# Block two without the products of ones by identity ahead of each norm's turn

## The edit

`WARM` goes from 12 to 0, so the loop in `keep_warm` has no rounds and its calls emit nothing. All else stays.

```diff
@@ -120,7 +120,7 @@
 PAIRS = NH // 2
 VALUE_BANK = 2
 MODS = 12
-WARM = 12
+WARM = 0
 ROW_LOADS = 9
```

## What the kernel has to compute

```python
def second_block(x, c, ...):
    c_act = jax.nn.silu(c)
    for l in range(DEPTH):                      # DEPTH = 2
        mod = (c_act @ ada_w[l] + ada_b[l])[:, None, :]
        sh1, sc1, g1, sh2, sc2, g2, sh3, sc3, g3 = jnp.split(mod, N_MOD, axis=-1)
        h = rmsnorm(x, norm_pre[l, 0]) * (1.0 + sc1) + sh1
        y = swiglu(h, ffn_w_gate[l, 0], ffn_w_up[l, 0], ffn_w_down[l, 0])
        x = x + 0.5 * g1 * rmsnorm(y, norm_post[l, 0])
        h = rmsnorm(x, norm_pre[l, 1]) * (1.0 + sc2) + sh2
        y = hybrid_mixer(h, mix_w_in[l], mix_b_in[l], mix_w_out[l], attn_sinks[l],
                         group_gain[l], rel_bias)
        x = x + g2 * rmsnorm(y, norm_post[l, 1])
        h = rmsnorm(x, norm_pre[l, 2]) * (1.0 + sc3) + sh3
        y = swiglu(h, ffn_w_gate[l, 1], ffn_w_up[l, 1], ffn_w_down[l, 1])
        x = x + 0.5 * g3 * rmsnorm(y, norm_post[l, 2])
    return x
```

## Baseline

| | |
|---|---|
| median of 3 runs | 2214.6 us (2212.84 to 2214.78) |
| profiled execution | 2215.34 us, span 2213.6 us |
| TensorE busy | 2091.5 us, 94% of the span |
| VectorE busy | 1579.5 us, 71% |
| ScalarE busy | 1027.9 us, 46% |
| mean granted clock of TensorE | 0.975 |
| chain that ended last, by engine | PE 70%, DVE 18%, issue 4%, DMA 3%, ACT 3% |

### One profiled run, no edit

One profiled execution on the slowest core, in us unless ns is written; L12 is line 12 of the kernel. 1 busy time (PEld: TensorE's weight loads), 2 busy tenths in 40 slices (PEclk: granted clock), 3 DMA queues, 4 the chain that ended last, 5 costly groups with the idle time before them and its releaser, 6 DMA issues.

```text
span 2213.6 us, 30959 instructions
## 1 busy us (share of the span) xinstructions
PE 2091.5 (94%) x11747; PEld 1803.3 (81%) x11747; DVE 1579.5 (71%) x2120; ACT 1027.9 (46%) x1485; POOL 61.7 (3%) x113
## 2 busy tenths in 40 slices
PE   3899899999799899999899999989999999999999
PEld 2788788888688788888799977689989998868998
DVE  5798699998698699999688843475567886136555
ACT  0111587787102477787543332344454334235444
POOL 0010000000010000000000001100000000010000
PEclk8999799999899899999999999999999999999999
DMA  8958598896668678988579951376475996306740
GB/s 288 313 175 304 241 361 338 338 370 235 216 225 302 278 282 338 377 337 323 184 283 335 330 172 39 120 266 231 166 252 179 337 335 202 107 1 234 258 136 20
DMA packets 252319, 543.80 MB, mean 246 GB/s; under 512 B 14338, under 2 KB 172572, under 8 KB 227612
## 3 DMA queue, kind: packets, MB, share of 16 engines
q1 hardware_dynamic: 252156, 542.03, 67.5%
q10 hardware_dynamic: 32, 0.02, 0.0%
HBM read 540.94 MB, written 1.07 MB: 245 GB/s over the span
## 4 chain that ended last, share of the span: by engine, by line
PE 70%; DVE 18%; issue 4%; DMA 3%; ACT 3%; SPq 1%; DVEq 0%; POOL 0%; ACTq 0%
PE ps L636 12%; PE ps L694 8%; DVE acc L1714 7%; PE ps L667 5%; PE ps L669 5%; PE ps L668 5%; PE ps L740 5%; PE ps L742 5%; PE ps L741 5%; DVE arena L1834 3%; DVE wsp L1753 3%; PE ps L780 2%; PE ps L782 2%; PE ps L781 2%; DVE ring_lo L1988 2%
## 5 line engine op out<-in xcount | busy, mean ns | idle before, releaser
L1988 DVE TENSOR_TENSOR ring_lo<-ring,wsg 128x1024 fp32r<-128x1024 f32 x384 | 459.7, 1223 | 45.7 <-ACT wsg L1388 38.8
L1753 DVE TENSOR_TENSOR wsp<-ring,wsp 128x1024 fp32r<-128x1024 f32 x264 | 321.5, 1223 | 195.3 <-ACT wsp L1340 188.6
L1388 ACT ACTIVATE wsg<-ring 128x1024 fp32r<-128x1024 f32 x384 | 405.8, 1059 | 82.3 <-PE ps L742 54.7
L1340 ACT ACTIVATE wsp<-ring 128x1024 fp32r<-128x1024 f32 x264 | 277.9, 1057 | 345.3 <-PE ps L669 249.6
L667 PE MATMUL ps<-hsp,wsp 128*128 128x256 f32 x1408 | 402.5, 286 | 13.2 <-DVE silu L1762 7.3
L668 PE MATMUL ps<-hsp,wsp 128*128 128x256 f32 x1408 | 399.6, 284 | 0.0
L669 PE MATMUL ps<-hsp,wsp 128*128 128x256 f32 x1408 | 399.4, 284 | 0.0
L636 PE MATMUL ps<-arena,ring 128*128 128x256 f32 (+1 forms) x1760 | 380.9, 383 | 3.9 <-PE ps L636 3.1
L636 PEld LDWEIGHTS ps<-arena,ring 128*128 128x128 f32 (+1 forms) x1760 | 318.3, 185 | 59.5 <-issue 7.1
L667 PEld LDWEIGHTS ps<-hsp,wsp 128*128 128x128 f32 x1408 | 271.2, 193 | 17.3 <-DVE silu L1762 8.1
L668 PEld LDWEIGHTS ps<-hsp,wsp 128*128 128x128 f32 x1408 | 271.4, 193 | 0.8
(11 more groups left out here) (246 smaller groups left out, 2216.6 us busy)
## 6 DMA issues: line engine op xcount, KB each, us to landing
ring<-in_w_expert_gate_dram SPq DMA_DIRECT2D x64, 1024.0 KB, 6.9
ring<-in_w_expert_up_dram SPq DMA_DIRECT2D x64, 1024.0 KB, 9.0
ring<-in_w_expert_down_dram SPq DMA_DIRECT2D x64, 1024.0 KB, 5.0
ring<-in_ada_w_dram SPq DMA_DIRECT2D x48, 1152.0 KB, 8.0
ring<-in_ffn_w_gate_dram SPq DMA_DIRECT2D x44, 1024.0 KB, 11.2
ring<-in_ffn_w_up_dram SPq DMA_DIRECT2D x44, 1024.0 KB, 13.7
ring<-in_ffn_w_down_dram SPq DMA_DIRECT2D x44, 1024.0 KB, 5.0
ring<-in_w_ada_dram SPq DMA_DIRECT2D x32, 1152.0 KB, 11.7
```

What stands on the lines that cost most here:

```text
L1388: act_(high_piece(n % HIGHS, j), piece(EXPERT_1[e], j), ACT.Identity).then_inc(S.whi, 1)
L1753: v_.tensor_tensor(split_part(at % SPLITS, 1, n), piece(unit, n), split_part(at % SPLITS, 0, n, F32), ALU.subtract).then_inc(S.wlo, 1)
L1988: v_.tensor_tensor(low_piece(EXPERT_1[e], j), piece(EXPERT_1[e], j), high_piece(n % HIGHS, j, F32), ALU.subtract).then_inc(S.wlo, 1)
```

## On the chip

The kernel needs nearly the same time, 0.36% more.

| | before | after |
|---|---|---|
| median | 2214.69 us (2212.84 to 2215.28, 6 runs) | 2221.99 us (2220.07 to 2225.96, 6 runs) |
| ratio | | 1.0036, 95% interval 1.0023 to 1.0048 |
| profiled execution | 2215.34 us, span 2213.6 us | 2220.07 us, span 2218.3 us |
| instructions | 30959 | 30673 |
| TensorE busy | 2091.5 us | 2080.4 us |

The kernel is slower by 7.3 us, with less work on TensorE. A second measurement gave 2220.14 us against 2214.61, ratio 1.0026 (1.0017 to 1.0036).

A forecast was written before the change was run, and what follows sets the result against it. The prediction put `turn_x` on the chain of waits at six norms, slowed by a lower clock: 3 x 2.5 + 2 x 2.9 = 13 us, some taken off, giving 2226.0 us, range 2217.0 to 2231.0.

The forecast's parts named there:

- Main cause: Six norm waits in block two: products lie off the path; without them longer idle lowers TensorE's clock and slows `turn_x`.
- The path: At the norms: the products delay no `turn_x`, while `turn_x` is on the chain, 2.96 us at full clock, 5.50 at half.
- The mis-sized term: `turn_x` at half clock: 2.5 us at three feed-forward norms, 2.9 us at two attention norms, 13 us in all.
- The 2 us taken off the sum: Some deducted from the 13 us, as the clock may not be low for all of `turn_x` at every place.
- The measure behind that term: Idle left before `turn_x`: 2.48 us kept it fast, 3.18 us did not; without products even the shortest is 3.4 us.
- The way to the other side: Clock falls at only one or two norms, shortest waits being just above 3.18 us: 2217 us; chance within 0.2% 0.15.

## Afterwards

### Why the prediction was right in its direction and high in its size

**Main cause: right.** The products were off the path, and leaving them out cost time because the granted clock of TensorE fell with the longer idle, so that `turn_x`, the products with the diagonal that end each norm's wait, ran partly at 1.2 GHz. The six `turn_x` took 25.96 us together before and 32.96 us after, 7.0 us more, and the kernel takes 7.3 us more (2214.69 to 2221.99). The clock was 0.53 in the slowest of them (6.73 us) and 1.00 in the one that did not change (3.84 us). With every wait filled with such products all six took 3.84 us, and the kernel took 2211.18 us: 10.8 us less than with none, for 9.9 us less in `turn_x`, and 3.3 us less than before. The nearness of 7.0 and 7.3 us is in part luck, as the spans of the two traces differ by 4.7 us only: the clock fell outside `turn_x` too, at other places in each trace.

**That a late `turn_x` is enough for the loss: shown within the noise.** With the waits filled and 1.7 us of products put behind each wait at full clock, the kernel took 2219.47 us, 8.3 us more than with the waits filled alone, for 9.4 us put in. That nothing else was in play is not shown. In the trace after the change the last 24 products ahead of the fourth norm's wait took 7.32 us, before 5.73; but with every wait filled they took 7.32 us too, so leaving the products out is not needed for it.

**The path: right at five norms, not at the third.** It was argued that the products delay no `turn_x` and that `turn_x` is on the chain of waits. Without them the waits are as long as before (3.94 us at the fourth norm, 3.95 before), and there its first 24 records stand in the chain with 5.50 us instead of 2.96. At the third norm the chain before ran through a transfer of feed-forward weights of 13.68 us and not through `turn_x`, which the prediction had not looked at. A longer `turn_x` need not pass whole to the end there: with the products put back ahead of the attention alone it took 5.26 us in place of 3.84, and from its start to that of the fourth 211.47 us passed, 211.89 before.

**The mis-sized term: 2.5 to 2.9 us at each of five norms, 13 us in all.** This took all of `turn_x` at half clock at every norm that was still fast. Counted as the prediction did, by the first 24 records ahead of a feed-forward stage and all 32 ahead of the attention, the traces have +1.34, +1.45, +2.28, +2.54 and 0 us: only the fourth was slow nearly throughout (0.53), in the second the clock was 0.70, and the fifth stayed at 1.00 behind the same 3.49 us of idle. The sixth, taken as slow already and unchanged, gave back 0.57 us (5.50 to 4.93). The 2 us taken off the sum, for a clock that is not low for all of `turn_x`, were too few; 2226.0 us was 4 us above the result.

**The measure behind that term: wrong.** The prediction ordered the norms by the idle time left over: 2.48 us without a fall, 3.18 us with one, so 3.4 us would fall. With four products in the middle of each wait the longest idle stretch was 2.43 us at three norms, yet `turn_x` took 4.89 to 5.47 us there, and the kernel took 2219.97 us. So the unbroken idle stretch alone does not decide; whether the smaller number of products or their later place did is not separated. The Trainium skill, page "TensorE: Matmul & The Clock Gate", section "Why this matters for your kernels", names idle gaps between bursts of products as what drops the clock in mid-kernel; the traces agree on the effect, but the length of the gap did not order the norms here.

**The way to the other side: it did not come about.** It was said that the clock might fall at one or two norms alone, for 2217 us. It fell at four of the five norms that had been fast, so the time did not come out there. Put back ahead of the attention alone the products gave 2215.81 us, ahead of the feed-forward stages alone 2214.18 us. These halves, 1.3 us above before and 0.3 us below, do not make up the whole 7.3 us: in the second the sixth `turn_x` took 3.84 us in place of the 6.76 before, while the fifth took 5.46 in place of 3.84; in the first the third and fourth took 5.26 and 5.35 us in place of the 6.12 and 6.73 with no products at all.

**Open.** Why the fifth norm keeps its clock where the second, with the same idle time and the same stage ahead of it, does not, was not tried. Two traces of the kernel after the change agree on it (3.84 us both times), yet with the products put back ahead of the feed-forward stages alone the fifth took 5.46 us behind 3.48 us of idle. So neither the norm nor the length of its idle time decides alone, and what does is not known. The times of the kernel after the change also spread over 3.7 us in one measurement and 5.9 in the other, and no trace shows in which stages the slower executions lost it.

### What to carry to other kernels

Products that nothing reads can be worth their place: where TensorE waits a few microseconds ahead of work on the critical path, look at the granted clock of that work before leaving them out, and fill the wait rather than a part of it. Price a fall of the clock by the records of the work behind the wait at either level, and take the full price as the upper end, not as the likeliest: here 7.0 of 13 us came due. Idle time in the trace says that a wait is at risk, not that it falls.

### What the runs showed of the hardware that was not expected

- The same 3.49 us of idle before the same products ended at a clock of 0.70 once and 1.00 once in one execution, and both repeated in a second execution within 0.03 us. The Trainium skill, page "TensorE: Matmul & The Clock Gate", section "Part 1: The HAM clock gate", says that the number of slow products varies from run to run of one kernel; at these norms the two traces agree with each other instead. In another kernel, with the products put back ahead of the feed-forward stages alone, the fifth norm had 3.48 us of idle and did fall, with `turn_x` at 5.46 us.
- Behind the third norm TensorE waits once for the feed-forward stage to fill, and the clock falls there in the kernel before, in the first of these lines. It does not in the kernel with every wait filled and the known delay, in the second, nor in the one with the products ahead of the attention alone, in the third, whose third `turn_x` was slow. A later `turn_x` is not the reason by itself: after the change it ended 3.1 us later than before, and in the 5 us that begin 20 us behind its start the clock was still 0.69, before 0.50. All three lines are the same stretch of the span (us, busy time of each engine, PEclk, DMA share, GB/s); the third `turn_x` began 3.1 us later in the second than in the first and 0.8 us later in the third.

```profile
1462.00:1470.00 8.00, 8.00 (x54) 8.00 (x53) 5.74 (x7) 2.04 (x2) 0.00 (x0) 0.74 0.43 136
```

```profile
1462.00:1470.00 8.00, 7.59 (x63) 7.59 (x64) 7.39 (x9) 2.76 (x3) 0.00 (x0) 1.00 0.15 43
```

```profile
1462.00:1470.00 8.00, 8.00 (x69) 8.00 (x68) 7.39 (x9) 2.42 (x3) 0.00 (x0) 1.00 0.26 76
```

- The clock also falls within the attention where TensorE shows no idle time. In the kernel before the stretch from 1340 to 1360 us has 20.00 us busy and 0.92; the stretch at the same distance behind the norm has 1.00 after the change.

```profile
1340.00:1360.00 20.00, 20.00 (x97) 16.71 (x96) 5.93 (x17) 6.33 (x24) 3.22 (x4) 0.92 0.00 0
```

```profile
1342.40:1362.40 20.00, 20.00 (x109) 17.04 (x108) 6.92 (x19) 6.33 (x24) 3.22 (x4) 1.00 0.03 8
```

Such a fall takes part in the single trace's difference, which is 4.7 us of span where the medians differ by 7.3 us: the stretch from the end of the second `turn_x` to TensorE's next wait took 136.14 us before and 134.46 us after, 1.7 us that this one execution of the kernel before lost there and that the change did not give.

The last 24 products ahead of the fourth norm's wait show the same: TensorE is busy throughout, and they took 5.73 us at 1.00 in the kernel before, in the first of these lines, and 7.32 us at 0.77 after the change, in the second. With every wait filled they took 7.32 us as well.

```profile
1642.16:1647.89 5.73, 5.73 (x25) 4.43 (x24) 3.33 (x9) 2.95 (x9) 0.00 (x0) 1.00 1.02 403
```

```profile
1643.29:1650.61 7.32, 7.32 (x25) 5.60 (x24) 3.33 (x9) 2.95 (x9) 0.00 (x0) 0.77 1.03 400
```
